# A ninth weight slot, norm vectors loaded early, residual rows loaded behind them

**Profile.** The page is one execution under the profiler, slowest core; times in us unless marked ns, Lnnn a source line. Parts: engine busy times, 40 slices in busy tenths (PEclk is TensorE's granted clock), DMA queues, the critical chain, the costliest instruction groups (busy, mean ns, idle before and its releaser), DMA issues.

```text
span 257.6 us, 3954 instructions; the slowest of 8 cores (247.7 to 257.6 us)
## 1 busy us (share of the span) xinstructions
PE 229.5 (89%) x1424; PEld 208.5 (81%) x1424; DVE 167.0 (65%) x272; ACT 155.3 (60%) x340; POOL 48.8 (19%) x77
## 2 busy tenths in 40 slices
PE   6599599069969999999997899999999995999994
PEld 6498599079959899989996878888889883788884
DVE  0021149631343989988999997787867673879644
ACT  2515767233567989889996477576767361384312
POOL 5000010000002291945595000000000002222000
PEclk9979979859979999999999999999999999799999
DMA  5999874596992648798400800000080598274013
GB/s 125 230 266 316 263 185 50 138 310 222 306 325 95 245 165 325 259 263 286 173 4 0 265 24 0 3 0 1 24 305 0 169 269 298 78 250 165 0 41 122
DMA packets 17675, 42.28 MB, mean 164 GB/s; under 512 B 2000, under 2 KB 8032, under 8 KB 17652
## 3 DMA queue, kind: packets, MB, share of 16 engines
q1 hardware_dynamic: 17464, 41.89, 51.6%
q0 software_dynamic: 192, 0.14, 0.4%
HBM read 40.58 MB, written 1.44 MB: 163 GB/s over the span
## 4 chain that ended last, share of the span: by engine, by line
PE 58%; DMA 19%; DVE 9%; SPq 8%; issue 3%; ACT 1%; DVEq 0%
PE bank L1360 15%; PE bank L1361 15%; PE bank L1362 15%; DMA x_raw<-in_xt 7%; DMA own_rows<-in_x_rows 5%; DMA distance<-by_distance 4%; SPq L612 4%; PE bank L1528 4%; PE bank L1384 3%; DMA w_raw<-in_w_tiles 3%; PE bank L1453 2%; PE bank L1517 1%; PE bank L1516 1%; DVE bank L1221 1%; DVE mix_lo L1036 1%
## 5 line engine op out<-in xcount | busy, mean ns | idle before, releaser
L1360 PE MATMUL bank<-u_hi,w_hi 128*128 128x256 f32 (+1 forms) x128 | 38.6, 301 | 0.8 <-DVE w_lo L1036 0.8
L1361 PE MATMUL bank<-u_lo,w_hi 128*128 128x256 f32 (+1 forms) x128 | 37.9, 296 | 0.0
L1362 PE MATMUL bank<-u_hi,w_lo 128*128 128x256 f32 (+1 forms) x128 | 37.9, 296 | 0.0
L796 ACT ACTIVATE w_hi<-w_raw 128x1024 fp32r<-128x1024 f32 x28 | 29.3, 1055 | 13.5 <-DMA w_raw<-in_w_tiles 13.5
L1036 DVE TENSOR_TENSOR w_lo<-w_raw,w_hi 128x1024 fp32r<-128x1024 f32 x20 | 26.2, 1320 | 8.0 <-ACT w_hi L796 7.9
L1384 PE MATMUL bank<-w_lat_raw,x_raw 128*128 128x192 f32 x96 | 19.8, 372 | 10.3 <-DMA x_raw<-in_xt 10.3
L1384 PEld LDWEIGHTS bank<-w_lat_raw,x_raw 128*128 128x128 f32 x96 | 18.9, 223 | 10.8 <-issue 10.7
L1360 PEld LDWEIGHTS bank<-u_hi,w_hi 128*128 128x128 f32 x128 | 24.4, 191 | 1.7 <-DVE w_lo L1036 1.0
L1361 PEld LDWEIGHTS bank<-u_lo,w_hi 128*128 128x128 f32 x128 | 24.4, 191 | 0.6
L1362 PEld LDWEIGHTS bank<-u_hi,w_lo 128*128 128x128 f32 x128 | 24.4, 191 | 0.6
L1036 DVE TENSOR_TENSOR x_lo<-x_raw,x_hi 128x1024 fp32r<-128x1024 f32 x6 | 7.3, 1224 | 21.4 <-ACT x_hi L796 21.4
(11 more groups left out here) (238 smaller groups left out, 640.5 us busy)
## 6 DMA issues: line engine op xcount, KB each, us to landing
w_raw<-in_w_tiles SPq DMA_DIRECT2D x30, 512.0 KB, 5.2
x_raw<-in_xt SPq DMA_DIRECT2D x12, 512.0 KB, 7.7
rows<-in_x_rows SPq DMA_DIRECT2D x12, 512.0 KB, 5.2
own_rows<-in_x_rows SPq DMA_DIRECT2D x4, 512.0 KB, 11.0
w_more_raw<-in_w_tiles SPq DMA_DIRECT2D x4, 512.0 KB, 5.2
xs_raw<-in_xt SPq DMA_DIRECT2D x3, 512.0 KB, 10.0
x_own<-in_x_own SPq DMA_DIRECT2D x1, 1024.0 KB, 8.5
w_end_raw<-in_w_tiles SPq DMA_DIRECT2D x2, 512.0 KB, 8.2
```

The costliest lines, as they stand in the source:

```text
L796: nc.scalar.activation(out, src, ACT.Copy, scale=scale).then_inc(done, 1)
L1360: nc.tensor.matmul(out, w_h, v_h, start=(first and i == 0), stop=False)
L1361: nc.tensor.matmul(out, w_h, v_l, start=False, stop=False)
L1362: ins = nc.tensor.matmul(out, w_l, v_h, start=False, stop=(last and i == len(triples) - 1))
```

**Timings so far.**

- time, median of 3 runs (lowest, highest): 261.02 us (259.87, 261.78)
- span of the profiled execution, slowest core (5): 257.6 us
- spans of the eight cores: 247.7 to 257.6 us
- mean granted TensorE clock: 0.947 to 0.973
- TensorE busy: 229.5 us, 89%
- VectorE, ScalarE, GpSimd busy: 65%, 60%, 19%
- transferred, slowest core: 42.28 MB

**Computes.**

```python
u = rms_norm(x, pre_norm); z = u @ w_in            # queries, latents, gates, window q/k/v
o_mla = mla_attention(...) * silu(g_mla)           # 4 heads, low-rank keys, chunk-causal
o_swa = swa_attention(...) * silu(g_swa)           # 8 heads, window of 128
y = concat([o_mla, o_swa]) @ w_out                 # 1024 x 1024: "out" tiles
h = x + rms_norm(y, post_norm)
e = rms_norm(p @ ple_proj, ple_norm)               # 256 x 1024: "proj" tiles
return h + sigmoid(h @ ple_gate) * e               # 1024 x 1024: "gate" tiles
```

**Patch.**

1. Slot 8 is added (`W_SPARE`), in memory of the latent keys that is dead once the low parts of the values are made and the keys are transposed. Tile out 0 takes it. Its load waits for `v_lo_done` 4 and the transposes kt 3 and kp 3, and not for a tile before it.
2. The later tiles move up by one slot: out 1, 2, 3 take the slots of out 4, 5, 6, and gate 0 that of out 7; gates 1 and 2 take "end", gate 3 the spare slot, gates 4, 5, 6 the slots of out 1, 2, 3, gate 7 the slot of proj 0.
3. The load of out 0 is placed 12 earlier in `agenda`, its high and low parts 3 earlier than before.
4. post_gain and ple_gain take the memory of the rotary tables and the two scratch tiles; `load_gains` issues them early, behind p, once the rotations are done.
5. x_own alone is loaded by `load_own` after the last attention product.

No product, activation or byte is added or removed. TensorE's order of steps is the same.

```diff
-W_RING, W_SLOTS = 4, 8
+W_RING, W_SLOTS, W_SPARE = 4, 9, 8
...
 W_SLOT = [n % W_RING for n in range(W_AT["proj", 0])] + [4, 5]
-W_SLOT += [W_SLOT[W_AT["out", k]] for k in Y_FIRST]
-W_SLOT += [6, 7] + [W_SLOT[W_AT["out", k]] for k in Y_LAST] + [4, 5]
+W_SLOT += [W_SPARE] + [W_SLOT[W_AT["out", k]] for k in Y_FIRST[:-1]]
+W_SLOT += [W_SLOT[W_AT["out", Y_FIRST[-1]]], 6, 7] + [W_SLOT[W_AT["out", k]] for k in Y_LAST] + [4]
...
-EARLIER = {"proj": 3.0, "k": 0.0, "uq_nope": 2, "gate": 2, "gm": -1, "out": -1, "qs": 3, "cq": 1, "v": -1.5}
+LOADED_EARLIER = {("out", Y_LAST[0]): 10.0}
+EARLIER = {("out", Y_LAST[0]): 2.0, "proj": 3.0, "k": 0.0, "uq_nope": 2, "gate": 2, "gm": -1, "out": -1, "qs": 3, "cq": 1, "v": -1.5}
...
         for early, part in BEFORE["weights"]:
-            add(use - early - EARLIER.get(w[0], 0.0), part, n)
+            early += LOADED_EARLIER.get(w, 0.0) if part == "load_w" else 0.0
+            add(use - early - EARLIER.get(w, EARLIER.get(w[0], 0.0)), part, n)
...
-    add(done - 0.7, "load_last")
+    add(start["score", 2, 0, 0] + 1, "load_gains")
+    add(start["y", Y_LAST[0], 0, 0], "load_own")
...
-        post_gain, ple_gain, turned, latent = overlay(
+        _, w_spare_raw, turned, w_spare_lo, w_spare_hi, latent = overlay(
+            [("last_turned", [P, 2, BANK], F32R), ("w_spare_raw", [P, D], F32)],
+            [("turned", [P, 2, BANK], F32R), ("w_spare_lo", [P, D], F32R), ("w_spare_hi", [P, D], F32R)],
+            [("latent", [P, NT, LAT], F32)])
+        post_gain, ple_gain, key_rotary, own_rotary, k_norm, k_swap = overlay(
             [("post_gain", [P, D], F32), ("ple_gain", [P, D], F32)],
...
                 if W_BEFORE[n] is not None:
                     sp.wait_ge(*w_used(W_BEFORE[n]))
+                elif W_SLOT[n] == W_SPARE:
+                    sp.wait_ge(v_lo_done, SLOTS)
+                    sp.wait_ge(*banks.full(("kt", SLOTS - 1)))
+                    sp.wait_ge(*banks.full(("kp", SLOTS - 1)))
...
-            def load_last():
-
-                sp.wait_ge(mul_done, len(TURNS))
+            def load_gains():
+
+                sp.wait_ge(k_rope_done, 2 * SLOTS)
+                sp.wait_ge(rope_step, 6)
                 sp.dma_start(post_gain[:, :], ...).then_inc(last_here, 16)
-                sp.dma_start(x_own[:, :, :], a["x_own"].rearrange("a p d -> p a d")).then_inc(last_here, 16)
                 sp.dma_start(ple_gain[:, :], ...).then_inc(last_here, 16)
+
+            def load_own():
+
+                sp.wait_ge(mul_done, len(TURNS))
+                sp.dma_start(x_own[:, :, :], a["x_own"].rearrange("a p d -> p a d")).then_inc(last_here, 16)
```

More of the change, by code:

```diff
@@ L426, in layer @@
                                           [("wkv_lo", [P, 2, HEADS, P], F32R), ("wkv_hi", [P, 2, HEADS, P], F32R)])
-        post_gain, ple_gain, turned, latent = overlay(
+        _, w_spare_raw, turned, w_spare_lo, w_spare_hi, latent = overlay(
[3 more added lines that the diff above has]
+        post_gain, ple_gain, key_rotary, own_rotary, k_norm, k_swap = overlay(
             [("post_gain", [P, D], F32), ("ple_gain", [P, D], F32)],
-            [("turned", [P, 2, BANK], F32R)],
-            [("latent", [P, NT, LAT], F32)])
+            [("key_rotary", [P, NT, 2, HALF], F32), ("own_rotary", [P, 2, OWN], F32), ("k_norm", [P, BT, ROPE], F32),
+             ("k_swap", [P, BT, ROPE], F32)])
         rows, ol_hi, ol_lo = overlay([("rows", [P, ROW_SLOTS, D], F32)],
@@ L446, in layer @@
         lead = sb("lead", [P, P])
-        key_rotary = sb("key_rotary", [P, NT, 2, HALF])
-        own_rotary = sb("own_rotary", [P, 2, OWN])
         lat_low = sb("lat_low", [P, 2, LAT])
-        k_norm = sb("k_norm", [P, BT, ROPE])
-        k_swap = sb("k_swap", [P, BT, ROPE])
         q_turned = sb("q_turned", [P, OWN])
@@ L553, in w_parts @@
             i = W_SLOT[n]
+            if i == W_SPARE:
+                return [t[:, :] for t in (w_spare_raw, w_spare_lo, w_spare_hi)]
             at = i if i < W_RING else (i - W_RING) % 2
@@ L684, in _ @@
             run({"load_x": lambda n: load_x(n) if n >= X_SLOTS + SLOTS else None, "load_w": load_w, "bias_skew": bias_skew,
-                 "load_constants": load_constants, "load_row": load_row, "load_p": load_p, "load_last": load_last,
+                 "load_constants": load_constants, "load_row": load_row, "load_p": load_p, "load_gains": load_gains, "load_own": load_own,
                  "store": store})
```

**Effect.** Change in run time: -1.5%.

The changed kernel takes 256.42 us in the median of 4 runs (256.11 to 258.56), the kernel before 260.77 in 4 runs beside it (259.87 to 261.78). The ratio is 0.985, with a 95% interval of 0.981 to 0.989: 1.5% faster, 4.35 us. Forecast were 256.6 us.

What follows compares the result with a forecast made beforehand. TensorE, busy 89%, was taken to bound the kernel, with a late load stalling it before out 3. Core 5 saves 3.34 + 1.63 - 0.60 = 4.37 us; 261.0 - 4.4 = 256.6 us, range 255.0 to 259.3.

Steps and rivals of the forecast that it cites:

- The slowest core: Spans of all cores: core 5 saves 4.37 us and ends last at 253.2, core 3 at 252.9, core 6 at 251.3.
- the first 200 us show no difference: Everything up to 200 us stays as before; nothing there is priced, and movement there would make the prediction wrong.
- 3.4 us outside the span: Median of the runs, 261.02, stands 3.4 us above the profiled slowest span, 257.6; that difference was left as is.
- The wait itself: TensorE's wait ahead of out 3 on core 5 goes whole with the earlier load: 3.34 us saved.
- The clock: The 27 products from out 3 to h on core 5 return to full clock: 1.63 us back, bounds 0 and 2.53.
- Edits at no cost: Out 0's moved conversions and load, and the early gain vectors (1 MB), fit into idle time: 0 us.
- What becomes late next: From first h transpose to last product, `make_h` comes late at full clock: 0.60 us charged, bounds 0 and 1.4.
- Rival 2: The tail after h does not lengthen and late cores gain more: 256.0 down to 254.6 us; 12%.
- Only the wait goes: TensorE still falls to 1.2 GHz for a stretch; gain 3.34 us, 0.60 not charged: 257.7 us; 12%.
- Another core sets the end: A slowest core with a short wait gains only 1.7 us: 259.3, no change by the bound; 14%.
- The wait moves to gate 0: Gate 0 landing over 9.0 us after issue delays `make_h`; 10.4 us gives 258.0; 4% slower, 4% no change.

Runs made afterwards that it cites:

- the added products: The kernel before with 12 unread 128x512 products ahead of out 3's first product; one undisturbed execution 258.87 us, the kernel before beside it 258.52 to 260.30.
- the control: The kernel before, unchanged, run beside the kernel with eight slots and early norm vectors; its execution took 259.37 us.
- their split: Kernel before with early norm vectors, eight slots, SyncE's distance-table step cut in two, its loads and the constants issued later: 250.72 us, ratio 0.962 to the kernel before.

**Why the prediction was right, and where it was not.**

The time came within 0.2 us, which is luck: two errors cancel.

**The slowest core.** Forecast was a slowest span of 253.2, on core 5; it is 254.5, on core 3. Core 3 was forecast to gain 1.68 and gained 2.05 in the stage and 0.44 in the tail, but arrived 2.3 us late. The step that failed is the sum's choice of cores from one profile: which core is slowest changes from one execution to the next, with what it loses before the stage. Other executions of the changed kernel end on core 1 (256.7), core 6 (254.2) and core 3 (254.1). The premise that the first 200 us show no difference failed with it; they differ as much between two executions of the unchanged kernel.

**3.4 us outside the span.** The median of some runs was set against the span of another. In every execution whose time and spans are known, of every kernel here, the two differ by 1.7 to 2.5 us (after: 1.98, 1.86, 1.91, 2.26). By that the profile of before belongs to a run near 259.6 us, not to the median. Taken rightly, the sum would have said 253.2 + 2.0 = 255.2.

**The wait itself**, 3.34 us: right. On core 5 out 3 starts 219.24 - 215.66 = 3.58 us sooner, which is the 3.34, 0.28 from the conversions below, and 0.05 less because the stage began that much later. That the slot alone removes the wait is shown. The load at out 3's old place was expected to keep its 7 us; it takes 3.5.

**The clock**, 1.63 us back: right in size (7.87 - 6.13 = 1.74, of which 0.08 is a slower first product behind the wait), and its cause, which the prediction only took from a rule and one core, is shown for this place by the added products.

**Edits at no cost.** Wrong twice, in the kernel's favour. The moved conversions bring 0.28 us. And the two gain vectors, priced as 1 MB at no cost, are nearly a cure of their own: the prediction saw that out 3's landing had them in its way and credited that only to gate 0. It didn't ask what the change would be without the slot.

**What becomes late next**, 0.60 us: mis-sized, 0.16 on core 5. The prediction took core 3's 27.22 as the tail at full clock. At full clock it is 26.8 after; what differs is a 128x1 addition on GpSimd, the first step of the root for the second 128 rows. VectorE and then GpSimd on core 3 before:

```profile
225.23 1.22 DVE L1036 TENSOR_TENSOR w_lo<-w_raw,w_hi 128x1024 fp32r<-128x1024 f32 x1
```

```profile
225.26 1.24 POOL L769 TENSOR_TENSOR mean<-halves 128x1 f32<-128x1 f32 x1 [4.06 <-ACT out_tok L996]
```

and on core 3 after:

```profile
223.92 2.35 DVE L1050 TENSOR_TENSOR w_end_lo<-w_end_raw,w_end_hi 128x1024 fp32r<-128x1024 f32 x2
```

```profile
225.52 0.80 POOL L783 TENSOR_TENSOR mean<-halves 128x1 f32<-128x1 f32 x1 [4.50 <-ACT out_tok L1010]
```

The addition ends 0.05 us after VectorE's pass, at 226.50 against 226.45 and at 226.32 against 226.27. Its length depends on how far VectorE's passes have come. On the 16 cores of the profiles before and after it starts 1.80 us behind the first h transpose and takes 0.66, 0.80 or 1.24 us (to 0.01), and the tail is 26.62, 26.78 or 27.22, some 25.97 more each time. The link holds beyond these two: from the end of GpSimd's root for these rows, two steps behind the addition, to the last product it is 23.25 to 23.31 us on 110 of the 112 cores of all 14 profiles. On core 5 before, whose products ran slowly, addition and pass met 0.6 us later in the pass; that the slow products shifted it is likely, not shown. Rival 2 foresaw no lengthening, for a reason (more room on VectorE) that isn't the one.

The Trainium skill (SBUF — State Buffer, Who interferes with whom) says that a VectorE instruction with two inputs in SBUF contends with a GpSimd instruction that reads SBUF, and that the port they share is locked for one of them. The trace agrees: `w_lo<-w_raw,w_hi` is of that kind, began first (225.23 against 225.26) and ended first, and behind it, beside `ht_lo<-bank,ht_hi` with one input in PSUM, GpSimd's next row takes 0.19 us.

**The rivals.** Only the wait goes: excluded, the clock is 1.00. Another core sets the end: it happened, with its gain in part, and the median still fell. The wait moves to gate 0: gate 0 landed in 3.4 to 4.8 us on the eight cores, where the time would have begun to rise at 9.0.

**What to carry to other kernels.**

A wait for a late load has at least two cures, an earlier slot or fewer bytes in the queue around it; try each alone before paying for both, since here memory for a ninth slot bought only 1.4 us beyond the early loads. Look for a queue that stands still on a wait of its own: cutting one step of SyncE in two and moving its second half and the constants back brought 7 us, more than the whole change. And in a kernel on eight cores price a change on all of them, against spans and times of the same execution.

**What was not expected of the hardware.**

- GpSimd's 128x1 addition, 0.19 us alone, lasts up to 1.24 us beside VectorE's 128x1024 pass over two SBUF tiles and ends 0.05 us behind it. On the chain to h this moved the kernel's end by up to 0.6 us.
- A wait of 2.11 us cost TensorE its clock and one of 2.96 us did not. What tells them apart is open; in this stretch no core of 12 fell once its gap was filled.
- A 512 KB load takes 3.2 to 5.4 us to land behind 1 MB and 4.8 to 8.5 us behind 2 MB, issued some 5 us ahead of it.
- Three tails of 27.5 to 27.9 us (core 7 of the control, core 5 with the early loads alone, core 7 with their split) have another late load: ScalarE waits 0.93, 0.77 and 2.69 us for a gate tile ahead of a square. All three kernels have eight slots; with nine, no undisturbed core's tail is over 27.22.
